# Hybrid network kernel: last down matrix in the gate's buffer, pointwise product in three float32r passes with three taps on TensorE, another order for the first chunk's merges

**Profiler page.** How to read it: one execution, slowest core, us unless ns; L and a number is a source line. 1 busy time by engine, 2 the same in 40 slices (tenths; PEclk the granted TensorE clock), 3 DMA queues, 4 the chain that set the end, 5 groups by cost and what they waited for, 6 DMA issues and landing times.

```text
span 2827.7 us, 32940 instructions
## 1 busy us (share of the span) xinstructions
PE 2457.4 (87%) x11214; PEld 1860.4 (66%) x11214; DVE 1960.6 (69%) x2242; ACT 1570.7 (56%) x1850; POOL 503.8 (18%) x424
## 2 busy tenths in 40 slices
PE   5999999699977938999999849997794799999992
PEld 4777788699973417888888734343341688888881
DVE  4666487677745467999999625888315799999973
ACT  4777524444422226888888633444412588888863
POOL 0132200222200000111110025777000111111100
PEclk9999999699998968999999969999897899999996
DMA  3333332567745257999999750010114699999975
GB/s 112 100 127 112 112 90 78 198 188 231 228 149 220 113 209 271 389 394 397 397 396 392 256 180 30 30 38 0 61 73 164 224 385 395 396 397 395 397 270 176
DMA packets 223129, 619.96 MB, mean 219 GB/s; under 512 B 9792, under 2 KB 80960, under 8 KB 223040
## 3 DMA queue, kind: packets, MB, share of 16 engines
q1 hardware_dynamic: 213824, 585.22, 55.3%
q0 software_dynamic: 9216, 33.56, 4.8%
HBM read 543.11 MB, written 75.63 MB: 219 GB/s over the span
## 4 chain that ended last, share of the span: by engine, by line
PE 75%; DVE 15%; DMA 4%; ACT 3%; issue 2%; DVEq 0%; POOL 0%; SPq 0%; POOLq 0%; ACTq 0%
PE ps L2093 37%; PE ps L245 11%; PE ps L1917 7%; DVE ps L1739 5%; PE ps L2216 4%; PE ps L2033 4%; PE ps L2158 3%; DVE arena L1359 1%; PE ps L1821 1%; PE ps L2083 1%; PE ps L2058 1%; PE ps L386 1%; PE ps L2112 1%; DMA gain<-in_norm_mix 1%; DVE idxu L1639 1%
## 5 line engine op out<-in xcount | busy, mean ns | idle before, releaser
L2093 PE MATMUL ps<-expert_high,expert_x_parts 128*128 128x512 f32 x2048 | 567.8, 394 | 15.1 <-DVE expert_x_parts L1677 15.1
L2093 PEld LDWEIGHTS ps<-expert_high,expert_x_parts 128*128 128x128 f32 x2048 | 386.8, 190 | 95.4 <-issue 10.8
L245 PE MATMUL ps<-stream_parts,weight_parts 128*128 128x512 f32 x1536 | 364.6, 395 | 0.1
L1672 DVE TENSOR_TENSOR expert_down_low<-expert_down,expert_high 128x1024 fp32r<-128x1024 f32 x256 | 301.3, 1221 | 42.2 <-ACT expert_high L1222 34.7
L245 PEld LDWEIGHTS ps<-stream_parts,weight_parts 128*128 128x128 f32 x1536 | 286.4, 188 | 62.8 <-issue 3.8
L1917 PE MATMUL ps<-arena 128*128 128x128 f32 (+1 forms) x2464 | 292.8, 282 | 24.8 <-DVE arena L1516 8.3
L1222 ACT ACTIVATE expert_high<-expert_gate 128x1024 fp32r<-128x1024 f32 x256 | 269.1, 1061 | 81.4 <-PE ps L2093 66.7
L1672 DVE TENSOR_TENSOR expert_gate_low<-expert_gate,expert_high 128x1024 fp32r<-128x1024 f32 x256 | 300.9, 1219 | 15.2 <-ACT expert_high L1222 12.8
L1672 DVE TENSOR_TENSOR expert_up_low<-expert_up,expert_high 128x1024 fp32r<-128x1024 f32 x256 | 295.9, 1220 | 22.1 <-ACT expert_high L1222 22.1
L1917 PEld LDWEIGHTS ps<-arena 128*128 128x128 f32 x2464 | 288.6, 198 | 29.3 <-issue 9.3
L1222 ACT ACTIVATE expert_high<-expert_down 128x1024 fp32r<-128x1024 f32 x256 | 263.6, 1061 | 78.6 <-DMA expert_down<-in_w_down 39.0
(11 more groups left out here) (225 smaller groups left out, 3083.8 us busy)
## 6 DMA issues: line engine op xcount, KB each, us to landing
expert_gate<-in_w_gate SPq DMA_DIRECT2D x64, 2048.0 KB, 12.4
expert_up<-in_w_up SPq DMA_DIRECT2D x64, 2048.0 KB, 11.1
expert_down<-in_w_down SPq DMA_DIRECT2D x64, 2048.0 KB, 11.9
arena<-nat SPq DMA_DIRECT2D x38, 512.0 KB, 6.2
arena<-in_w_in SPq DMA_DIRECT2D x32, 512.0 KB, 4.8
arena<-qk_t SPq DMA_DIRECT2D x28, 512.0 KB, 7.2
nat<-arena SPq DMA_DIRECT2D x24, 512.0 KB, 3.4
qk_t<-arena SPq DMA_DIRECT2D x16, 512.0 KB, 3.2
```

Of the source, the lines that this page charges most:

```text
L245: last = pe.matmul(out, lhs[:, a_, k, :], rhs(b_, k), start=(k == 0 and n == 0), stop=(k == KT - 1 and n == len(parts) - 1))
L1672: dve.tensor_tensor(LOW[kind][:, k, :], RAW[kind][:, k, :], HIGH[:, slot_of(kind, e, k), :], ALU.subtract).then_inc(ms["low"], 1)
L2093: last = pe.matmul(ps[:, bank + half_, :], lhs[:, x_, k, :], w_[:, half_ * HALF:(half_ + 1) * HALF], start=(k == 0 and n == 0), stop=(k == ...
```

**Timings so far.**

| what | value |
|---|---|
| time, median of 3 runs | 2828.74 us (2827.58 to 2831.55) |
| the profiled execution's own time; its span | 2829.51 us; 2827.7 us |
| busy: PE, DVE, ACT, POOL | 2457.4, 1960.6, 1570.7, 503.8 us |
| mean of one low-part subtraction of a weight row block on DVE, 128x1024 (L1672) | 1.22 us |
| mean of one high-part copy of the same size on ACT (L1222) | 1.06 us |
| mean of one tap addition on POOL (L968); of one tap product on ACT (L1286) | 2.36 us; 1.15 us |
| 1750 to 1900 us: granted TensorE clock | 0.97 of full speed |
| the norm ahead of the conformer, on the chain: the gain's DMA, 11.74 us, lands | 1667.33 us |
| first load of the last norm, on the chain: 2793.25 us plus 12.68 us | 2805.93 us |

**Task.**

```python
def centred_depthwise_conv(x, w):            # w: (31, ch) in the conformer
    ...
def conformer_conv_mixer(hn, w_pw1, b_pw1, dw_w, dw_b, ln_g, ln_b, w_pw2, b_pw2):
    a, gate = jnp.split(hn @ w_pw1 + b_pw1, 2, axis=-1)
    u = a * jax.nn.sigmoid(gate)
    u = centred_depthwise_conv(u, dw_w) + dw_b
    u = jax.nn.silu(layer_norm(u, ln_g, ln_b))
    return u @ w_pw2 + b_pw2

def expert_choice_moe(hn, w_router, w_gate, w_up, w_down):     # 16 experts, 128 tokens each
    ...
    xin = hn[bidx, tok]
    hid = (jax.nn.silu(jnp.einsum('becd,edf->becf', xin, w_gate))
           * jnp.einsum('becd,edf->becf', xin, w_up))
    y = jnp.einsum('becf,efd->becd', hid, w_down) * aff[..., None].astype(hn.dtype)
    return jnp.zeros_like(hn).at[bidx, tok].add(y)

def reference(x, ...):
    for i in range(DEPTH):                                     # DEPTH = 2
        hn = rms_norm(x, norm_mix[i])
        mix = gated_deltanet_mixer(...) if i == 0 else conformer_conv_mixer(...)
        x = x + mix
        x = x + expert_choice_moe(rms_norm(x, norm_ffn[i]), ...)
    return rms_norm(x, final_norm)
```

**Modification.**

- Mixture: the down matrix of expert 15 goes into the gate buffer, as soon as each half of expert 15's gate matrix has been used. The next norm's gain is loaded at the start of each mixture, not after it.
- Conformer: its norm writes high and low parts of the activations; the pointwise weights are split too (copy on ScalarE, subtraction on VectorE), and the product is 96 float32r matmuls in place of 32 float32 ones. Three taps are diagonal float32 matmuls, so the VectorE chain has 17 steps in place of 19, the last five of which come behind the next tile's gating. The matrix of the second product is loaded behind the last pointwise product. All loops there are unrolled.
- Scan: for the first chunk the merges run pairwise over the directions, the copies of `v` (step `r`, chunk 0) are gone, and one PSUM pair changes sides.

```diff
+PE_ALONE = (("p4", 0), ("p4", 1), ("c4", 0), ("c4", 1), ("ct4", 0), ("ct4", 1), ("p5", 0), ("p5", 1), ("ct5", 0), ("ct5", 1))
...
-DVE_ALONE = (("pn4", 0), ("pn4", 1), ("x4", 0), ("xt4", 0), ("x4", 1), ("pn5", 0), ("xt4", 1), ("arg", 0), ("xt5", 0),
-             ("pn5", 1), ("arg", 1), ("xt5", 1), ("mt", 0), ("mt", 1))
-DVE_ZERO = (("r", 0), ("r", 1), ("pn4", 0), ("pn4", 1), ("x4", 0), ("o", 0), ("xt4", 0), ("x4", 1), ("o", 1), ("arg", 0),
+DVE_ALONE = (("pn4", 0), ("pn4", 1), ("x4", 0), ("x4", 1), ("xt4", 0), ("xt4", 1), ("pn5", 0), ("arg", 0), ("pn5", 1),
+             ("xt5", 0), ("xt5", 1), ("arg", 1), ("mt", 0), ("mt", 1))
+DVE_ZERO = (("pn4", 0), ("pn4", 1), ("x4", 0), ("o", 0), ("xt4", 0), ("x4", 1), ("o", 1), ("arg", 0),
...
+def home(kind, e):
+
+    return GATE if kind == DOWN and isinstance(e, int) and e == E - 1 else kind
...
-    first, end = (1 if name in ("qs", "ks", "oq") else 0), (NT - 1 if name in ("kv", "s", "vs") else NT)
+    first, end = (1 if name in ("qs", "ks", "oq", "r") else 0), (NT - 1 if name in ("kv", "s", "vs") else NT)
...
-PE_TURNS, POOL_TURNS = turns(PE_STEPS, {0: PE_ZERO}), turns(POOL_STEPS)
+PE_TURNS, POOL_TURNS = turns(PE_STEPS, {-1: PE_ALONE, 0: PE_ZERO}), turns(POOL_STEPS)
...
+    with ExitStack() as below:
+        PWL = below.enter_context(nc.sbuf_tensor("pointwise_low", [P, 2, 2, KT, P], F32R))
+        below.enter_context(nc.sbuf_tensor("below_high", [P, 144 * K], F32))
+        PWH = below.enter_context(nc.sbuf_tensor("pointwise_high", [P, 2, KT, P], F32R))
...
-        return pair(4) if k == 0 and d == 1 else pair(2)
+        return pair(4) if k == 0 and d == 0 else pair(2)
...
+    PE_TAPS = 3
+    CHAIN = CF_TAPS - POOL_TAPS - PE_TAPS
+    EARLY, BEFORE_LOW, FIRST_PRODUCTS = 12, 9, 6
+    dg_e = [[part(182 + 1.5 * u + 0.5 * n, P) for n in range(PE_TAPS)] for u in range(2)]
+
+    def w_turn(ch, n):
+
+        return PROJ + 2 * ch + (1 if n else 2)
...
-            if i:
+            if i == 1:
+                sp.wait_ge(c_pe, PE_AT["xr", d, 0])
+            elif i:
                 sp.wait_ge(c_dve, DVE_AT["r", d, i - 1])
             sp.dma_start(v_n[d], nat[chunk(i, d), :, 2 * H:3 * H, :]).then_inc(c_qkv[d], 16)
...
-                sp.dma_start(RAW[kind][:, rows, :], src[:, rows, :]).then_inc(ms[f"w{kind}{part_}"], 16)
+                sp.dma_start(RAW[home(kind, e)][:, rows, :], src[:, rows, :]).then_inc(ms[f"w{home(kind, e)}{part_}"], 16)
...
             sp.wait_ge(xs_done, NT + before(n, "xs_done"))
+            load_gain(sp, n + 1)
...
-            reload(DOWN, E - 1)
+            for part_ in range(2):
+                sp.wait_ge(ms["used"], tile_of(GATE, E - 1, (part_ + 1) * KT // 2) + base["used"])
+                load(DOWN, E - 1, part_)
...
-        load_gain(sp, 2)
...
+        for ch in range(KT - 2):
+            for n in (1, 0):
+                sp.wait_ge(e_mm, 2 * ch + (1 if n else 2))
+                sp.dma_start(wag[ch % 2][n], a["w_pw1"][ch + 2 + KT * n]).then_inc(e_w[ch % 2], 16)
+        sp.wait_ge(e_mm, 2 * KT)
         sp.dma_start(w2, a["w_pw2"].rearrange("(k p) n -> p k n", p=P)).then_inc(w2_loaded, 16)
...
+        for ch in range(KT):
+            u = ch % 2
+            if ch >= 2:
                 pool.wait_ge(e_conv, ch + 1)
-                for j in range(1, POOL_TAPS):
-                    pool.wait_ge(e_prod, (ch + 2) * POOL_TAPS + j + 1)
-                    pool.wait_ge(e_padd, ch * (POOL_TAPS - 1) + j)
-                    pool.tensor_tensor(sum_e[u], prod_e[0] if j == 1 else sum_e[u], prod_e[j % 2], ALU.add
-                                       ).then_inc(e_padd, 1)
+            for j in range(1, POOL_TAPS):
+                pool.wait_ge(e_prod, ch * POOL_TAPS + j + 1)
+                if j > 1:
+                    pool.wait_ge(e_padd, ch * (POOL_TAPS - 1) + j - 1)
+                q = ch * POOL_TAPS + j
+                pool.tensor_tensor(sum_e[u], prod_e[1 - q % 2] if j == 1 else sum_e[u], prod_e[q % 2], ALU.add
+                                   ).then_inc(e_padd, 1)
...
-        norm_act(act, 2, True)
+        norm_act(act, 2, True, parts=True)
         act.wait_ge(e_small, 48)
-        act.sem_inc(e_prod, 2 * POOL_TAPS)
-        with act.Fori(0, KT // 2) as it:
-            for u in range(2):
-                ch = it * 2 + u
-                act.wait_ge(e_taps, ch)
-                act.activation(dg_e[u], ident, ACT.Copy,
-                               scale=dww[:, ds(ch, 1), POOL_TAPS:POOL_TAPS + 1].rearrange("p o j -> p (o j)")
-                               ).then_inc(e_diag, 1)
-                act.wait_ge(e_mm, 2 * ch + 1)
-                act.wait_ge(e_pre, ch + 2)
-                act.activation(sg_e[u], pair(2), ACT.Sigmoid, bias=ccol[:, ds(ch + KT, 1)]
-                               ).then_inc(e_sig, 1)
-                act.wait_ge(e_pre, ch + 3)
-                for j in range(POOL_TAPS):
-                    tap = dww[:, ds(ch, 1), j:j + 1].rearrange("p o j -> p (o j)")
-
-                    act.wait_ge(e_padd, ch * (POOL_TAPS - 1) + 1 + (max(j - 3, 0) + 1 if j >= 2 else 0))
-                    act.activation(prod_e[j % 2], pre_e[u][:, j:j + T], ACT.Copy, scale=tap).then_inc(e_prod, 1)
+
+        def w_high_part(ch, n):
+            act.wait_ge(e_w[ch % 2], 32 * (ch // 2 + 1))
+            if ch:
+                act.wait_ge(e_mm, 2 * ch - (1 if n else 0))
+            act.activation(PWH[:, n], wag[ch % 2][n], ACT.Copy).then_inc(w_high, 1)
+
+        def diagonals(ch):
+            if ch >= 2:
+                act.wait_ge(e_taps, ch - 1)
+            for n in range(PE_TAPS):
+                j = POOL_TAPS + n
+                last = act.activation(dg_e[ch % 2][n], ident, ACT.Copy, scale=dww[:, ch, j:j + 1])
+            last.then_inc(e_diag, 1)
+
+        def sigmoid(ch):
+            act.wait_ge(e_mm, 2 * ch + 1)
+            act.wait_ge(e_pre, ch + 2)
+            act.activation(sg_e[ch % 2], pair(2), ACT.Sigmoid, bias=ccol[:, ch + KT:ch + KT + 1]).then_inc(e_sig, 1)
+
+        def products_of(ch, lo, hi):
+            act.wait_ge(e_pre, ch + 3)
+            for j in range(lo, hi):
+                q = ch * POOL_TAPS + j
+                if q >= 2:
+                    act.wait_ge(e_padd, (q - 2) // POOL_TAPS * (POOL_TAPS - 1) + max((q - 2) % POOL_TAPS, 1))
+                act.activation(prod_e[q % 2], pre_e[ch % 2][:, j:j + T], ACT.Copy, scale=dww[:, ch, j:j + 1]
+                               ).then_inc(e_prod, 1)
+
+        w_high_part(0, 1)
+        w_high_part(0, 0)
+        diagonals(0)
+        sigmoid(0)
+        w_high_part(1, 1)
+        for ch in range(KT):
+            if ch < KT - 1:
+                w_high_part(ch + 1, 0)
+            products_of(ch, 0, FIRST_PRODUCTS)
+            if ch < KT - 1:
+                sigmoid(ch + 1)
+            if ch < KT - 2:
+                w_high_part(ch + 2, 1)
+            products_of(ch, FIRST_PRODUCTS, POOL_TAPS)
+            if ch < KT - 1:
+                diagonals(ch + 1)
...
-            if i == 0:
-                dve.tensor_copy(R[d], v_n[d]).then_inc(c_dve, 1)
-                return
...
-        norm_dve(dve, 2, True)
+        norm_dve_parts(dve, 2)
         dve.sem_inc(e_pre, 2)
         dve.sem_inc(e_conv, 2)
         dve.wait_ge(e_small, 48)
         dve.wait_ge(e_zero, 4)
-        with dve.Fori(0, KT // 2) as it:
-            for u in range(2):
-                ch = it * 2 + u
-                dve.wait_ge(e_sig, ch + 1)
-                dve.wait_ge(e_prod, (ch + 1) * POOL_TAPS)
-                dve.wait_ge(e_mm, 2 * ch + 2)
-                dve.scalar_tensor_tensor(pre_e[u][:, CF_TAPS // 2:CF_TAPS // 2 + T], pair(0), ccol[:, ds(ch, 1)],
-                                         sg_e[u], ALU.add, ALU.mult).then_inc(e_pre, 1)
+
+        def w_low_part(ch, n):
+            dve.wait_ge(w_high, w_turn(ch, n))
+            dve.tensor_tensor(PWL[:, ch % 2, n], wag[ch % 2][n], PWH[:, n], ALU.subtract).then_inc(w_split, 1)
+
+        def gated(ch):
+            dve.wait_ge(e_sig, ch + 1)
+            dve.wait_ge(e_mm, 2 * ch + 2)
+            if ch >= 2:
+                dve.wait_ge(e_prod, (ch - 1) * POOL_TAPS)
+                dve.wait_ge(e_taps, ch - 1)
+            dve.scalar_tensor_tensor(pre_e[ch % 2][:, CF_TAPS // 2:CF_TAPS // 2 + T], pair(0), ccol[:, ch:ch + 1],
+                                     sg_e[ch % 2], ALU.add, ALU.mult).then_inc(e_pre, 1)
+
+        def chain(ch, lo, hi):
+            acc = pair(4 + 2 * (ch % 2))
+            if lo == 0:
                 dve.wait_ge(e_pre, ch + 3)
-                dve.wait_ge(e_taps, ch + 2)
-                acc = pair(4 + 2 * u)
-                for n in range(CHAIN):
-                    j = POOL_TAPS + 1 + n
-                    tap = dww[:, ds(ch, 1), j:j + 1].rearrange("p o j -> p (o j)")
-                    if n:
-                        dve.wait_ge(e_chain, ch * CHAIN + n)
-                    dve.scalar_tensor_tensor(acc, pre_e[u][:, j:j + T], tap, acc, ALU.mult, ALU.add
```

(149 more changed lines are left out.)

5 lines of the change are left out of this document (removed).

**Predicted.** The prediction took TensorE's waits at the mixtures' ends and a nearly level VectorE chain and TensorE in the conformer loop as the bounds; 33 + 19 + 4 + 2 = 58 us less gave 2771 us, 2757 to 2787 us in 8 of 10 cases.

**Effect.**

| | before | after |
|---|---|---|
| time, median of 4 runs each | 2830.14 us (2827.58 to 2833.18) | 2762.23 us (2761.52 to 2764.25) |
| profiled execution; its span | 2829.51 us; 2827.7 us | 2761.56 us; 2759.7 us |
| busy: PE, DVE, ACT, POOL | 2457.4, 1960.6, 1570.7, 503.8 us | 2432.1, 1977.6, 1582.1, 509.8 us |
| granted TensorE clock over the span | 0.935 | 0.937 |

A forecast was written before the change was run, and what follows sets the result against it.

The forecast's parts named there:

- the mixtures' ends: Last two down products of both mixtures: TensorE's wait for the last down matrix shrinks, saving 14 and 19 us, 33 in all.
- the scan: First chunk of the scan: its new order and the missing copies give perhaps 2 us.
- the conformer loop: Eight conformer tiles, 262 us before: shorter TensorE product and 17 VectorE steps make 243 to 246 us, 17 to 20 less.
- The early gains: Norm ahead of the conformer loop: the gain loaded earlier gives back about 2 us.
- the first product: First pointwise product of the conformer: 7 us shorter, counted in the 4 us saved ahead of the loop.
- the forecast's own terms for the tiles: Conformer loop: eight tiles at 29.7 us and a first wait of 8 us for the taps, 243 to 246 us.
- 1.43 us a chain step: VectorE chain of the conformer loop: a step costs 1.43 us, so 17 steps take 24.4 us.
- The VectorE chain and TensorE were nearly level: Conformer loop before: 32.9 us a tile, with a chain step at 1.43 us and a pointwise product at 28.6 us.
- 5 us for that: Ahead of the conformer loop: norm at VectorE's pace costs 3 us more, splitting the first weights 2 us more.
- VectorE would need 29.7 us a tile: Changed conformer loop: 17 steps, gating, sum and two subtractions, 24.4 + 2.9 + 2.4 us; TensorE needs 27 us.
- the strongest doubt: New conformer loop locks its engines into a 41 us cycle, adding 65 us, ending near 2855 us; slower given 0.02.

**Why the forecast held in sum, and which of its terms were off.**

The changed kernel took 2762.2 us in place of 2830.1 us, ratio 0.975. The forecast was 58 us less, the result 68 us. That it came so near is in part luck, as its terms missed in both directions: 6 us too many at the mixtures' ends, and too few by 7 us in the conformer stage, 3 us in the scan and 5 us at the kernel's end. The largest causes are these: in both mixtures the last down matrix no longer waits for a buffer (27.4 us by the traces, 27.9 us when that part alone was put into the kernel before), and in the conformer loop an operand's address no longer comes from a register (16 us when that alone was changed). The early gains gave 10.6 us by the traces and 12 us by putting them back. The three-pass product with its new order and two more taps on TensorE gave some 9 us net, the stretch with the scan 5 us. By the traces these are 27.4, 15.2, 10.6, 8.6 and 5.3 us, 67 of the 68 us that the spans differ by.

1. *The mixtures' ends, where TensorE stood still while the last down matrix was loaded into the buffer of the one before, would save 33 us: right in mechanism, 6 us too large.* After the change the last two down products stand 3.4 us apart; 3.3 us had been forecast. But the gap in the second mixture was 15.2 us before, not 20.6 us. The chain of waits leaves TensorE at the moment when it frees half of the shared buffer, and TensorE then worked on for another 5.4 us. The end of the work has to be read from the engine's own timeline (2756.2 us), not from the point where the chain steps over to the load (2750.7 us).

2. *The conformer loop would save 17 to 20 us, for the reason that VectorE has 17 steps in place of 19 and TensorE a shorter product: the figure fell short, and the reason holds only in part.* This is the step that failed. The loop, with its first product, saved 31.8 us where 24 to 27 us were forecast (7 of them for the first product; the forecast's own terms for the tiles, 8 x 29.7 + 8 = 246 us in place of 262 us, give 16 us and not 17 to 20), and half of the 31.8 us comes from something not priced at all. The forecast took 1.43 us a chain step over from the rolled loop. Written out, the step takes 1.325 us. With nothing changed but the tap coefficient's address, from register to constant, 19 steps fell from 27.09 to 25.14 us and the kernel from 2830.4 to 2814.5 us. The whole loop written out, at float32 and with 19 steps, gained the same 16 us. The waits against register values were left in place in the first of these runs, so they aren't the cause. The rows of the kernel before show what is: between two steps VectorE's sequencer runs a register operation of 0.057 us for that address, behind the wait for the earlier step, and starts the step 0.05 us later. How much of the 0.108 us is that operation and how much the register operand itself no run separates, as both went together.

3. *The VectorE chain and TensorE were nearly level, the product at 28.6 us: level they were, but TensorE's side was read too long.* 28.6 us was the slowest of five products in a row (28.8 us on TensorE's own timeline, where the others took 27.6 to 28.2 us), and the tap behind each pause took 2.0 to 3.5 us. With the constant address TensorE waited 1.7 us a tile in place of 1.8 to 3.0 us, the mean granted clock of five tiles rose from 0.97 to 1.00 (2.4 GHz), and every product took 27.6 us and every tap 2.0 us. The same matmuls took 147.1 us in place of 152.2 us; 2 of these 5 us were in the products and 3 us in the taps. A bound that is read at a reduced clock is no floor. A third engine was level too: with the constant address VectorE waited 1.1 us a tile for GpSimd's last addition, so a loop with the float32 product would not have gone much below 31 us a tile by a faster VectorE alone.

4. *Three passes and three taps: each needs the other, and together they give little.* Four variants, all with constant addresses, from the first pointwise matmul to the last sum, plus the norm ahead:

| product, taps on TensorE | norm, us | loop, us | sum |
|---|---|---|---|
| float32, one (order of before) | 20.6 | 277.5 | 298.1 |
| float32, three | 19.6 | 289.0 | 308.6 |
| three passes, one | 28.6 | 266.3 | 294.9 |
| three passes, three (the change) | 28.6 | 260.9 | 289.5 |

   The float32 product with three taps has TensorE busy without a pause, 27.47 + 5.15 = 32.6 us a tile. The passes take the product from 27.5 us to 96 x 0.227 = 21.8 us, and VectorE then sets the pace, busy for 113.9 of 116.6 us in four tiles. Of the 17 us that the loop gained over the float32 one, 8 us went to the norm, where VectorE scales and subtracts for each of eight token tiles, and to the split of the first weights. The forecast had 5 us for that. Put the other way, with three taps on TensorE in both, going back to the float32 product costs 19 us. What the new order of the steps gives by itself was not tried.
   A float32 matmul of 512 columns took 27.47 / 32 = 0.858 us, a float32r one 0.227 us, 3.8 times less. The Trainium skill, "FP8 and Floating Point Precision", section "TensorE Precision Notes", states four passes through the array for true float32; by that, an estimate, three passes take three quarters of 27.47 us, 20.6 us, and the rows' 21.8 us agree within 6%.

5. *VectorE would need 29.7 us a tile: 29.15 us were measured, by two errors that nearly cancel.* 17 steps at 1.325 us take 22.5 us, 1.9 us less than forecast. But the two weight subtractions, priced at 1.22 us each, took 9.0 us in two tiles, 4.1 us more. In that kernel a subtraction that begins early within a running GpSimd addition lasts 3.0 to 3.1 us, and one that begins 0.45 us before an addition's end 1.53 us: each ends about 1.1 us after the addition does. One that begins in GpSimd's idle time, at 1757.68 us, lasts 1.22 us. One addition in each tile, which begins within a subtraction, was stretched too, from 2.4 to 3.2 us. With one tap on TensorE the subtractions kept 1.22 us, because they began within 0.2 us of an addition's end or together with an addition, and it was two additions a tile that gave way, by 0.8 and 1.1 us. The chain steps, which read one operand from PSUM (the memory that TensorE writes its sums to) and one from SBUF (the memory that holds the tiles), kept 1.275 to 1.294 us throughout. That is why moving two taps off VectorE brought 0.4 us a tile and not 2.65 us. The Trainium skill, "SBUF — State Buffer", section "SBUF: two separate sides", states that a VectorE operation with two SBUF inputs and a GpSimd operation that reads SBUF exclude each other, and that the one that starts first holds the port pair for its whole length. The durations above agree with that, but of pairs that began within 0.02 us of each other (such as 1754.04 and 1754.05 us) the addition gave way although it stands first; whether it really came first the rows do not settle. That it is this port was not isolated by a run of its own.

6. *The early gain would bring 2 us: it brought 5.9 us before the conformer and 4.8 us at the end.* The forecast gave no working for its 2 us, and had no term for the fact that the stream's load is two, the first 6.5 us long, and that only the gain waits behind the second. At the end of the kernel it had counted nothing, though the same load stood there. With the gains put back, the changed kernel took 2774.3 us in place of 2762.2 us.

7. *The scan would bring 2 us: 5.3 us were measured to the first expert's gather.* From one and the same product before the scan (it starts at 493.9 to 495.4 us) to that gather it took 561.7 to 565.2 us in four traces with the old order and 557.1 to 558.3 us in four with the new one, 3 to 8 us less. Which of its three edits brings that was not tried. Part of the spread goes with one VectorE multiplication beside two GpSimd memory clears: it took 6.5 us in all four traces with the new order and in the one of 565.2 us, and 3.0 us in the other three. Why it varies between the programs stays open.

Against the strongest doubt, that the new loop would lock its engines into a cycle of 41 us a tile: a tile took 29.15 us, and the pipelined order gave no such cycle.

**What to carry to other kernels.**

Before a loop is taken as bound by the count of its steps, look at the interval between dependent steps and not only at their duration: what fills the gap (here the register operation for an operand's address, in all 0.108 us on each of 152 steps) may be the cheaper thing to remove. The last item of a pipeline deserves its own buffer plan, as a buffer that is free by then costs nothing and the wait for the usual one is paid in full. Put small loads that a stage needs at its start ahead of the large ones on the queue, and read an engine's end from its own timeline.

**What the runs showed of the hardware that was not expected.**

- A VectorE instruction of 128x1024 in a dependent chain with one operand addressed by a register follows its predecessor after 1.433 us, with a constant address after 1.325 us; the recorded duration is 1.29 us in both. In the rolled loop the sequencer runs a register operation of 0.057 us behind the wait, before each step.
- VectorE's subtraction of two SBUF tensors beside GpSimd additions took 3.0 to 3.1 us in place of 1.22 us in about half of the cases. Two more chain steps a tile shifted the starts and took all of it away, from 1724 us on; instead two additions of GpSimd a tile took 3.2 and 3.5 us in place of 2.4 us.
- A load of 512 KB behind 4 MB on one queue landed after 11.7 us; the 1.5 MB issued first landed after 6.5 us.
